# Reordering vector and scalar work at three seams of a two-layer trunk with a dense and an expert layer

### What does this kernel compute?

```python
for layer in range(DEPTH):
    xn = rmsnorm(h, norm_mix_g[layer])
    proj = xn @ w_in[layer]
    ...
    a = chunk_window_attention(q, k, v, attn_sinks[layer])
    p = multiscale_pool(u, pool_w[layer], pool_scale[layer])
    h = h + jnp.concatenate([a, p], axis=-1) @ w_out[layer]
    xn = rmsnorm(h, norm_ffn_g[layer])
    if layer % 2 == 0:
        f = swiglu(xn, dense_w_gate[i], dense_w_up[i], dense_w_down[i])
    else:
        f = moe_swiglu(xn, moe_w_router[i], moe_w_gate[i], moe_w_up[i], moe_w_down[i])
    h = h + f
return rmsnorm(h[:, N_META:], final_norm_g)
```

### Which lines change?

Dense end: for the last pair, VectorE no longer splits the last down group ahead of the low part of the hidden tile and the four additions, but behind them. The first of the two last down groups is computed with the slice of the hidden tile outermost and the output tile innermost, so that its first half needs only the earlier pair. In layer 1 the sum of squares moves behind the first query tile. The rows of the hidden tiles are padded from 272 to 288 elements.

Expert entry: ScalarE splits the third expert group ahead of the gather evictions. VectorE computes the gates between the two halves of the gather evictions, and its low part of the third group comes last.

End: one filler product on TensorE in place of four.

```diff
+ROW = 288
...
-            ff_hi = r2.enter_context(nc.sbuf_tensor("ff_hi", [P, 4, 2, L], F32R))
-            ff_lo = r2.enter_context(nc.sbuf_tensor("ff_lo", [P, 4, 2, L], F32R))
+            r2.enter_context(nc.sbuf_tensor("space4", [P, 16], F32))
+            ff_hi = r2.enter_context(nc.sbuf_tensor("ff_hi", [P, 4, 2, ROW], F32R))[:, :, :, 0:L]
+            ff_lo = r2.enter_context(nc.sbuf_tensor("ff_lo", [P, 4, 2, ROW], F32R))[:, :, :, 0:L]
...
-                if l:
-                    square_sum(2 * l)
...
-                    if l == 0 and gg == 0:
-                        square_sum(0)
+                        if gg == 0 and c == 1 - l:
+                            square_sum(2 * l)
...
+                q = 2 * n + a
+                if q == 2 * STEPS - 2:
+
+                    for f in range(4):
+                        pe.wait_ge(ff_lo_ready, 2 * n + 1 + f // 2)
+                        for d in range(4):
+                            if f == 0:
+                                pe.wait_ge(down_added, 4 * (q - 1) + d + 1)
+                            slot, c = (2 * n + f // 2) % 4, f % 2
+                            m = split_product(bank[:, 4 + d, 0:L], whi[:, d, f], wlo[:, d, f],
+                                              ff_hi[:, slot, c, :], ff_lo[:, slot, c, :], f == 0, f == 3)
+                            if f == 3:
+                                m.then_inc(down_part if d < 3 else weights_done, 1)
+                    return
                 pe.wait_ge(ff_lo_ready, 2 * n + 2)
-                q = 2 * n + a
...
-            keep_clock(0, 4)
+            keep_clock(0, 1)
             scatter()
...
             act.activation(rms[:], bank[:, 2, 0:NT], ACT.Sqrt, bias=eps[:], scale=1.0 / D).then_inc(tok_rms_ready, 1)
+            split(MOE + 2)
...
             gathered_high(0, 3)
-            split(MOE + 2)
...
-                    if n:
+                    if n and pair < 2 * STEPS - 1:
                         split(g + 2 + AHEAD)
                     hidden_rest(pair)
                     if n:
                         add_down(pair - 2, g + 2)
+
+            split(MIX1 - 1)
             split(MIX1)
...
-            for part in range(4):
+            for part in range(2):
                 gathered_rest(0, part)
-            dve.nop().then_inc(e_h_ready, 1)
-            dve.nop().then_inc(slot_at_ready, 1)
-            split(MOE + 2)
             dve.wait_ge(gap_exp_ready, NT)
...
             gates_of(0)
+            for part in range(2, 4):
+                gathered_rest(0, part)
+            dve.nop().then_inc(e_h_ready, 1)
+            dve.nop().then_inc(slot_at_ready, 1)
+            split(MOE + 2)
             end = dve.value_load(rounds[0:1, 0:1], min_val=EXPERTS // 2, max_val=EXPERTS)
```

### Where does the old version spend its time?

The page is one execution under the profiler, slowest core; times in us unless marked ns, Lnnn a source line. Parts: engine busy times, 40 slices in busy tenths (PEclk is TensorE's granted clock), DMA queues, the critical chain, the costliest instruction groups (busy, mean ns, idle before and its releaser), DMA issues.

```text
span 1420.7 us, 21185 instructions
## 1 busy us (share of the span) xinstructions
PE 1400.8 (99%) x7850; PEld 1215.1 (86%) x7850; DVE 1141.2 (80%) x992; ACT 935.1 (66%) x813; POOL 34.7 (2%) x56
## 2 busy tenths in 40 slices
PE   8999999999999999999999999999999999999997
PEld 7899999999888888888888888888888888888886
DVE  7776655556767888898898889888889888888987
ACT  5554333335457777777777777777777777777775
POOL 3000000000001000000000000000000000000000
PEclk9999999999999999999999999999999999999999
DMA  9334544454424999999999999999999999999993
GB/s 361 144 121 161 184 169 174 175 178 149 149 90 170 366 379 361 394 362 379 344 361 373 373 392 373 374 335 373 376 364 393 374 343 363 380 377 370 376 372 128
DMA packets 61329, 425.52 MB, mean 300 GB/s; under 512 B 7360, under 2 KB 7360, under 8 KB 10816
## 3 DMA queue, kind: packets, MB, share of 16 engines
q1 hardware_dynamic: 59968, 419.59, 77.3%
q0 software_dynamic: 1280, 4.72, 1.5%
HBM read 418.51 MB, written 5.77 MB: 299 GB/s over the span
## 4 chain that ended last, share of the span: by engine, by line
PE 93%; DVE 3%; ACT 2%; issue 1%; DMA 0%; SPq 0%; DVEq 0%; ACTq 0%
PE bank L517 29%; PE bank L519 29%; PE bank L518 29%; PE bank L913 2%; DVE w_lo L1304 1%; PE bank L844 1%; ACT w_hi L970 1%; PE bank L696 1%; PE bank L679 1%; DMA raw<-w_mix 0%; PE bank L668 0%; DVE xn_lo L1310 0%; PE bank L525 0%; ACT prob L1011 0%; PE bank L786 0%
## 5 line engine op out<-in xcount | busy, mean ns | idle before, releaser
L1304 DVE TENSOR_TENSOR w_lo<-raw,w_hi 128x2048 fp32r<-128x2048 f32 x394 | 896.3, 2289 | 187.6 <-ACT w_hi L970 186.2
L970 ACT ACTIVATE w_hi<-raw 128x2048 fp32r<-128x2048 f32 x394 | 753.6, 1915 | 147.9 <-PE bank L519 147.1
L517 PE MATMUL bank<-w_hi,xg_hi 128*128 128x512 f32 x896 | 354.6, 396 | 1.7 <-DVE w_lo L1304 1.7
L519 PE MATMUL bank<-w_hi,xg_lo 128*128 128x512 f32 x896 | 349.4, 390 | 0.0
L518 PE MATMUL bank<-w_lo,xg_hi 128*128 128x512 f32 x896 | 348.7, 389 | 0.0
L519 PEld LDWEIGHTS bank<-w_hi,xg_lo 128*128 128x128 f32 x896 | 168.2, 188 | 36.1
L517 PEld LDWEIGHTS bank<-w_hi,xg_hi 128*128 128x128 f32 x896 | 168.3, 188 | 35.5 <-DVE w_lo L1304 2.5
L518 PEld LDWEIGHTS bank<-w_lo,xg_hi 128*128 128x128 f32 x896 | 168.5, 188 | 33.3
L517 PE MATMUL bank<-xn_hi,w_hi 128*128 128x272 f32 (+1 forms) x608 | 178.6, 294 | 2.3 <-DVE w_lo L1488 1.1
L517 PE MATMUL bank<-w_hi,ht_hi 128*128 128x512 f32 x448 | 176.3, 394 | 0.0
L519 PE MATMUL bank<-xn_hi,w_lo 128*128 128x272 f32 (+1 forms) x608 | 175.6, 289 | 0.0
(11 more groups left out here) (201 smaller groups left out, 1198.1 us busy)
## 6 DMA issues: line engine op xcount, KB each, us to landing
raw<-w_moe SPq DMA_DIRECT2D x336, 1024.0 KB, 7.3
raw<-w_ffn SPq DMA_DIRECT2D x42, 1024.0 KB, 4.8
raw<-w_mix SPq DMA_DIRECT2D x16, 1024.0 KB, 5.3
h_t<-x_t SPq DMA_DIRECT2D x4, 272.0 KB, 5.6
raw<-w_mix SPq DMA_DIRECT2D x4, 256.0 KB, 6.1
raw<-w_mix SPq DMA_DIRECT2D x2, 512.0 KB, 8.2
acc<-h_tok POOLq DMA_DIRECT2D x1, 1024.0 KB, 11.0
h_tok<-acc SPq DMA_DIRECT2D x1, 1024.0 KB, 8.4
```

The source lines that it names most:

```text
L517: pe.matmul(o, a_hi, b_hi, start=start, stop=False)
L519: return pe.matmul(o, a_lo, b_hi, start=False, stop=stop)
L970: act.activation(w_hi[:, g % SPLIT, :], raw[:, g % RAW, :], ACT.Copy).then_inc(hi_ready, 1)
L1304: dve.tensor_tensor(w_lo[:, g % SPLIT, :], raw[:, g % RAW, :], w_hi[:, g % SPLIT, :].bitcast(F32), ALU.subtract).then_inc(lo_ready, 1)
```

### How long did it take before?

| | before |
|---|---|
| time, median of 3 (lowest to highest) | 1420.92 us (1420.82 to 1422.94) |
| profiled execution, its own time | 1422.45 us |
| its span | 1420.7 us |
| TensorE busy | 1400.8 us (99%) |
| VectorE busy | 1141.2 us (80%) |
| ScalarE busy | 935.1 us (66%) |
| granted TensorE clock, mean | 0.999 |

### What was predicted before the run?

TensorE, busy for 99% of the span, was taken to bound the kernel; gains of 2.2 (dense end), 1.6 (expert entry) and 0.9 us (end) sum to 4.7 us, from 1420.9 to 1416.2 us, range 1414.4 to 1418.5 us.

### What happened to the run time?

About level: a run takes 0.47% less time than it did.

The changed kernel takes 1415.41 us (median of 5 runs, 1414.17 to 1416.55), the kernel before 1421.16 us beside it (5 runs, 1420.82 to 1422.94). The ratio is 0.9953, with a 95% interval of 0.9942 to 0.9963: a gain of 5.3 to 8.2 us, and the forecast time of 1416.2 us lies 0.8 us from the median.

What follows compares the result with a forecast made beforehand.

Steps and rivals of the forecast that it cites:

- expert entry: TensorE waits 1.7 us in two pieces for low parts of weights; nearly all was to go: 1.6 us.
- later sum of squares: Dense end: TensorE waits 0.8 us for the squares; a query tile ahead of the sum was to cover it.
- padded rows: Hidden tiles' rows, padded: counted as nothing in the sum.
- additions ahead of the split: Dense end: TensorE stands 1.4 us because the last additions wait behind a split; this wait should vanish.
- end: VectorE's final additions stand 0.89 us for a scatter queued behind 2.00 us of filler; could start 0.9 us earlier.
- TensorE bounds the kernel, and each seam is a listed wait: Whole kernel: TensorE busy 99% of the span; only its losses at three seams, each a listed wait, can be regained.
- Additions first, and half of the next down group free of the last pair: Dense end: both steps together remove the 1.4 us wait; the moved split, about 2.3 us, runs under a down group.
- feared price, four sums that end together behind two splits: Dense end, strongest way to be slower: TensorE waits out two 2.3 us splits, giving 1423.0 us; slower had chance 0.03.
- Both halves of the entry are needed: Expert entry: early split on ScalarE, plus VectorE's split covering the loop's entry, remove nearly all of 1.7 us: 1.6 us.

### Why was the prediction right in the time and too small in its terms?

The main cause of the measured gain is that TensorE no longer waits for VectorE at the dense layer's end and at the expert entry: with the order of the splits at these two places put back, and all else of the change kept, the kernel took 1419.36 us, 2.5 us under the 1421.89 us of the kernel before, where the whole change took 1415.41 us, 5.75 us under the 1421.16 us beside it. By TensorE's own times the two seams are worth 1.69 and 2.27 us of some 6.7 us; the later sum of squares gives 1.11, the shorter filler 1.01 and the padded rows 0.63 us.

That the forecast time of 1416.2 us lies 0.8 us from the median is luck in part. The forecast sum of 4.7 us lies under the measured gain, 5.3 to 8.2 us, and 2 us under what TensorE's stretches give; the medians lie 5.75 us apart, and the start, which the change does not touch, moves an execution by up to 3 us.

| term of the sum | forecast, us | measured, us |
|---|---|---|
| additions ahead of the split | 1.4 | 1.69 |
| later sum of squares | 0.8 | 1.11 |
| expert entry | 1.6 | 2.27 |
| end | 0.9 | 1.01 |
| padded rows | 0 | 0.63 |
| sum | 4.7 | 6.7 |

The additions and the padded rows are measured by undoing that part alone, the expert entry from its stretch before and after (with the two seams put back it was 2.23 us longer than in the changed kernel). The sum of squares and the end are read from their stretches; neither was undone by itself.

**TensorE bounds the kernel, and each seam is a listed wait: right in kind.** Every listed wait that the change was forecast to remove is gone, none came in its place, and the 939 us of expert work behind them kept its length to 0.06 us.

**The sizes: each term too small.** The forecast took the listed idle time as the loss. That time begins at the modelled end of the matmul before, which in a stream lies well behind the start of the next one, and it ends at the start of the first matmul, which runs alone. TensorE's timeline of the kernel before, at the longer wait of the expert entry:

```profile
452.85 0.39 PE L518 MATMUL bank<-w_lo,xg_hi 128*128 128x512 f32 x1
453.08 0.39 PE L519 MATMUL bank<-w_hi,xg_lo 128*128 128x512 f32 x1
454.94 0.50 PE L517 MATMUL bank<-w_hi,xg_hi 128*128 128x512 f32 x1 [1.47 <-DVE w_lo L1304]
455.28 0.39 PE L518 MATMUL bank<-w_lo,xg_hi 128*128 128x512 f32 x1
455.51 0.39 PE L519 MATMUL bank<-w_hi,xg_lo 128*128 128x512 f32 x1
```

A matmul of the stream starts 0.23 us behind the one before, though each lasts 0.39 us. The one after the wait starts 1.86 us behind its forerunner, 1.63 us too late, and the next one 0.34 us behind it, another 0.11 us: the loss is 1.74 us, where the bracket says 1.47. The shorter wait at the entry loses 0.48 us by the same reckoning, where its bracket says 0.21. Together that is 2.22 us, and 2.27 us was measured. The page "TensorE: Matmul & The Clock Gate" of the Trainium skill, section "Step-by-step: what each phase is for", says that in a stream the drain of one matmul overlaps the fill of the next, and that a single one which can't hide its drain takes longer. The lengths shown here agree, 0.50 and 0.39 us for the same shape, as far as modelled ends can show it; why the next matmul starts 0.34 us behind in place of 0.23 no run here shows.

**"The padded rows I count as nothing": this step failed.** With the rows of the hidden tiles back at 272 elements and the 16 spare elements ahead of them gone, a down group of 48 matmuls took 6.05 us in place of 6.01 or 6.02, and the dense layer lost 0.63 us. Nothing in the old profile's waits shows this: no engine stands. What changed is the spacing of the matmuls that stream the padded tile; a gate and up pair, which streams another tile, took 12.1 us either way. Why the spacing changes is not shown.

**Additions first, and half of the next down group free of the last pair: right in the wait, half of the reason not needed.** The forecast had the wait vanish by both steps. With only the split put back in front of the additions, TensorE stood 1.5 us again and lost 1.69 us: the split holds VectorE for 2.29 us, and ahead of it VectorE stands 2.53 us until ScalarE has the high part. With only the old loop put back, the stretch took 18.03 against 18.02 us: the low part of the last pair and the first additions are done over 2 us before they are needed, once the split is out of their way. So the reordered loop is dead weight here, and its feared price, four sums that end together behind two splits, was not paid either: the two splits, 4.49 us, ran under a down group of 6 us, and TensorE did not wait.

**Both halves of the entry are needed: right, and they add.** The forecast was that nearly all of the entry's 1.7 us of waits would go, by an early split on ScalarE and a VectorE split that covers the loop's entry. With ScalarE's early split alone 0.96 us came, and TensorE still stood 1.1 us, since VectorE's gates and 1.05 us of loop entry lay between its splits. With VectorE's order alone 1.17 us came. The early split mends the first late weight group; the split that moved behind the gates, to the front of the loop, mends most of the second (1.47 us listed before, 0.31 us with VectorE's order alone). The "TensorE: Matmul & The Clock Gate" page of the Trainium skill, section "Architectural detail: the array is 16× 32×32, not 1× 128×128", gives VectorE a strict first-in first-out queue of 8 instructions. No run here shows that depth; the traces show VectorE's next split without idle time when the loop's entry comes behind a split of 2.3 us, and 1.05 us late when it comes behind a row of 0.17 us.

**The end: right.** The forecast had VectorE's final additions start 0.9 us earlier, since the scatter would no longer queue behind four filler products. The idle 0.89 us of VectorE went, and the stretch shrank by 1.01 us.

### What carries over to other kernels?

In a kernel whose matmul engine is busy 99% of the time, look for the few waits at the seams between stages, and ask which piece of work stands in front of the one that is waited for, though nobody needs it yet: moving a 2.3 us split, with the 2.5 us that it waited for its own input, behind four additions gave 1.7 us. Reckon the loss of a wait from the distance between the starts of matmuls, less the spacing in the stream, and add the slow first matmul; TensorE's listed idle time came out 0.2 to 0.3 us short each time here. Put a long instruction in front of a loop's entry, so that the entry passes under it (here 1.05 us), and undo each part of a change by itself: one of the parts here did nothing.

### What did the runs show of the hardware that was not expected?

The padded tile: matmuls that stream 272 columns from rows of 288 elements, with 16 spare elements ahead of the tile, start about 0.0008 us closer together (0.04 us over 48) than from rows of 272; the gate and up groups, whose tile keeps its rows of 272, take 12.1 us a pair with the padding and without it. Whether the longer rows or the 64 bytes ahead of the tile do it is open.

The start: the first down product starts at 130.16 us in the changed kernel, at 131.63 us in the kernel before and at 133.32 us in the kernel without the padding, though the work up to there is the same. Busy time and granted clock of TensorE in stretches of that last kernel:

```profile
core 0: us, PE busy (x), PEclk, DMA share, GB/s
9.10:13.00 3.90, 3.87 (x30) 1.00 1.06 413
13.00:15.50 2.50, 0.43 (x4) 1.00 1.00 420
15.50:19.00 3.50, 3.37 (x16) 0.57 1.01 405
19.00:24.00 5.00, 5.00 (x40) 0.96 1.04 420
```

And in the changed kernel:

```profile
13.00:15.50 2.50, 1.51 (x13) 1.00 1.01 420
15.50:19.00 3.50, 3.50 (x28) 1.00 1.01 403
```

Without the padding TensorE was busy for 0.43 us of the 2.5 us ahead of 15.5 us, and in the 3.5 us behind that it was granted 0.57 of full speed, close to the lower of its two levels, 1.2 and 2.4 GHz: 16 matmuls in place of 28. The kernel with both seams put back shows the same, with 0.29 us busy and then a clock of 0.55. It doesn't always come: with only ScalarE's split put back, TensorE was busy for 0.30 us in that stretch, and the clock stayed at 1.00. Waits for the first weights, 0.4 to 2.8 us in the runs here, and in two runs this loss of clock go with the spread of the start, 130.1 to 133.3 us, which is more than any one part of the change is worth; neither was tried by itself. So the parts were read from stretches of the trace, which repeat to within 0.1 us (0.2 us for the expert layer's 939 us) where an edit leaves them alone, and only the two seams together from times.
